# Block 0 in another order, weight stores held back or put off, squares written elsewhere, in an eight-core hybrid decoder block

## Chip, cores and metric

One Trainium2 chip, eight cores, one program on each; no core talks to another. Each core computes two of the sixteen sequences. The metric is device time in microseconds (us) of the slowest core. A profiled execution gives the span of each core, from its first to its last instruction, and the rows shown below are of the slowest one, core 6.

## What is computed

One layer on the residual stream `h` (16 meta tokens ahead of 2048 tokens, 1024 wide), cut from the reference to what matters:

```python
u = rms_norm(h, norm_mix_g) @ w_in                  # 2576 columns
c_val, c_gate, q, k, v, g, gate_lr = split(u)       # 512, 512, 256, 256, 512, 512, 16
y_conv = silu(layer_norm(causal_depthwise_conv31(c_val * sigmoid(c_gate))))
log_a  = log_sigmoid(gate_lr @ w_gate2 + gate_b) / 16         # decay of each key dimension
o      = chunked_gated_linear_attention(q, k, v, log_a)       # 4 heads, chunks of 64
y_gla  = rms_norm(o per head) * silu(g)
h = h + concat(y_conv, y_gla) @ w_out
h = h + (silu(n @ w_gate) * (n @ w_up)) @ w_down,   n = rms_norm(h)   # 2816 wide
out = rms_norm(h)                                    # meta positions dropped
```

## The kernel before

A core's 4096 tokens are eight blocks of 512 (`T`), each of four token tiles of 128. Three sets of `h` tiles (`h[0..2]`, `NH`) rotate over the blocks. Each block goes through a mixer (everything up to the product with `w_out`) and a feed-forward part (FFN).

The mixer consists of units, small functions that add instructions for all engines. Part 1 of a mixer norms and transposes the four token tiles (`transp` into `xT`, on TensorE or, for blocks from 2 on, as a DMA transpose issued from ScalarE's queue, L607), computes the gated values of the four channel groups into `vT` (units c0 to c3, L706), copies `vT` sixteen times two into the tile `rep`, from which the convolution reads (L735), and the decay gate (`gate_z`, L681). Part 2 has the value tiles v (L754), the convolution (L780), layer norm (L798, `ln_apply` L923), k, q, scores, state and outputs (`o_tile`, `y_tile`), the output gates g (`gate_tile`, L1025) and the eight products with `w_out` (L1113). `ycv`, `ysq` and `yth` of the layer norm lie in `rep`, so a block's copies into `rep` come after the layer norm of the block before.

Two parts are interleaved with the FFN of an earlier block. `spread` gives each unit a due place, a share of the FFN's length: part 2 of block b+1 from 0.01 to 0.6 of FFN b (`PART2`), the second norm of b+1 from 0.69 to 0.88 (`LATE`), part 1 of block b+2 from 0.64 to 0.96 (`PART1`), the load of its tokens from 0.22 to 0.5. Block 0's mixer, and part 1 of block 1, lie ahead of the first FFN. The due places give ranks; `schedule` then plays a list schedule with a planner's costs for every instruction and transfer, and that fixes the order on each engine and each DMA-issuing queue. On the chip every queue runs in that order: an instruction that waits holds up all behind it.

Weights are 48 tiles of 128x2048, in float32 in `wpack`. The first use of a tile loads it through GpSimd's queue (`wpack`, converted to bfloat16 on the way, 1 MB read, 0.5 MB written) into a ring slot and stores it from there to `wsc` through SyncE's queue; later uses load 0.5 MB from `wsc` through SyncE's queue. There are two rings of four slots, one for the mixer and one mainly for the FFN; a slot is loaded again when its readers are done, the store among them.

```python
P.add("pool", lambda e: e.dma_start(out=dst, in_=wpack[tile]), R=after, W=[B_], dkey=f"wp{sl}")    # L425
stored.add(tile)
P.add("sp", lambda e: e.dma_start(out=wsc[tile], in_=dst), R=[B_], W=[Bwsc[tile]], dkey=f"ws{sl}") # L427
```

At the start SyncE's queue issues block 0's tokens, the norm weights and the constants (the last is `gng`); GpSimd's queue issues two gate and value tiles, the constant `wgl`, two more, then the eight token tiles of blocks 1 and 2, and after block 0's last token tile the four tiles of v and g (L487). VectorE scales four constants (L518 to L524), which wait for all constants. The sums of squares of the norms are taken on ScalarE (L571, L581, L1202); the squares themselves, which nobody reads, go to `xn_tm`, the two buffers that also hold the normed tiles on their way to the transposes.

## Time and profile before

| | |
|---|---|
| time, median of three runs | 1711.01 us (1623.04, 1711.01, 1715.51) |
| profiled execution | 1634.82 us, span of core 6 1633.3 us |
| spans of the eight cores | 1602.9 to 1633.3 us |
| busy: TensorE, VectorE, ScalarE, GpSimd | 1484.7, 796.6, 510.6, 220.5 us |
| moved | HBM read 245.24 MB, written 41.94 MB, 176 GB/s over the span |

Busy time of an engine is the time in which one of its instructions ran. The granted clock is that of TensorE, 1.00 being 2.4 GHz and half of it 1.2 GHz. The DMA share is the mean busy share of the core's sixteen DMA engines; transfers that overlap on an engine can carry it above 1.

### The profile page before, as it was taken

To read this page: it belongs to the slowest core of one execution; us is meant where nothing else is said; L and a number is where in the kernel's file an instruction comes from. 1 tells how busy PE (TensorE), PEld (TensorE's weight loads), DVE (VectorE), ACT (ScalarE), POOL (GpSimd) and SP (SyncE) were. 2 spreads that over 40 slices of the span, in tenths; PEclk is the share of its full clock that TensorE was granted. 3 is DMA by queue.
4 is the path that set the end of the run, shared out by engine and by line. 5 is a ranking of instruction groups with operands and counts; after the bars stand their busy time and mean duration, and the time that the engine had idled before them with its cause. 6 is when DMAs were issued, how large, how long until landed. Compare 5 with 4: busy or idle time off the path is not lost.

```text
span 1633.3 us, 26086 instructions; the slowest of 8 cores (1602.9 to 1633.3 us)
## 1 busy us (share of the span) xinstructions
PE 1484.7 (91%) x8066; PEld 682.2 (42%) x8066; DVE 796.6 (49%) x1685; ACT 510.6 (31%) x808; POOL 220.5 (14%) x277
## 2 busy tenths in 40 slices
PE   1688895889999998999899998999989999999994
PEld 0344442434344443444344443444444444444442
DVE  4337553532486245842476344851577344743423
ACT  2254541212533045311543135321443135221111
POOL 2023041001230013100230004000130003000000
PEclk9998998999999999999999999999999999999997
DMA  9955699999755775567735865556735665457541
GB/s 220 248 162 119 192 210 133 160 206 274 247 148 163 205 213 162 147 183 212 226 117 152 193 215 192 150 173 196 250 124 154 188 195 176 142 153 190 199 155 52
DMA packets 144055, 293.96 MB, mean 180 GB/s; under 512 B 63264, under 2 KB 80032, under 8 KB 143920
## 3 DMA queue, kind: packets, MB, share of 16 engines
q1 hardware_dynamic: 76832, 223.99, 44.3%
q0 software_dynamic: 15120, 54.60, 15.5%
q10 hardware_dynamic: 51968, 13.70, 6.6%
q8 instruction: 69, 1.13, 0.3%
q14 instruction: 66, 0.54, 0.1%
HBM read 245.24 MB, written 41.94 MB: 176 GB/s over the span
## 4 chain that ended last, share of the span: by engine, by line
PE 69%; DMA 17%; issue 4%; DVE 3%; ACT 3%; SPq 3%; ACTq 1%; POOL 0%; DVEq 0%; POOLq 0%
PE ps L613 50%; PE ps L1178 13%; DMA h<-xin 4%; DMA wring<-wpack 3%; DMA out<-h 2%; DMA xT<-xn_tm 2%; DMA wring<-wsc 2%; SPq L735 2%; DMA gng<-gla_norm_g 2%; DMA wsc<-wring 1%; PE ps L789 1%; ACTq L735 1%; PE ps L695 1%; PE ps L805 1%; DVE h L1211 1%
## 5 line engine op out<-in xcount | busy, mean ns | idle before, releaser
L613 PE MATMUL ps<-x2T,wring 128*128 128x512 bf16 x2816 | 641.1, 382 | 13.8 <-DVE ftmp L1162 12.9
L613 PEld LDWEIGHTS ps<-x2T,wring 128*128 128x128 bf16 x2816 | 273.3, 98 | 352.1 <-issue 38.3
L1178 PE MATMUL ps<-wring,actT 128*128 128x512 bf16 x1408 | 317.8, 382 | 14.6 <-DMA wring<-wsc 6.8
L1162 DVE SCALAR_TENSOR_TENSOR ftmp<-ftmp,ps 128x512 f32<-128x512 f32 x176 | 120.3, 684 | 244.5 <-ACT ftmp L1161 228.5
L1178 PEld LDWEIGHTS ps<-wring,actT 128*128 128x128 bf16 x1408 | 137.4, 98 | 187.5 <-issue 28.5
L1161 ACT ACTIVATE ftmp<-ps 128x512 f32<-128x512 f32 x176 | 104.6, 594 | 264.6 <-PE ps L613 224.3
L613 PE MATMUL ps<-xT,wring 128*128 128x512 bf16 x768 | 179.7, 386 | 6.3 <-ACT mtmp L718 4.8
L1164 DVE SCALAR_TENSOR_TENSOR actT<-ftmp,ps 128x512 bf16<-128x512 f32 x176 | 120.4, 685 | 31.9 <-PE ps L613 27.3
L613 PE MATMUL ps<-wring,xT 128*128 128x512 bf16 x512 | 123.3, 389 | 0.1
L613 PE MATMUL ps<-wring,yT 128*128 128x512 bf16 x512 | 118.3, 379 | 2.4 <-DMA wring<-wsc 2.3
L613 PEld LDWEIGHTS ps<-xT,wring 128*128 128x128 bf16 x768 | 75.6, 99 | 99.5 <-issue 13.9
L581 ACT ACTIVATE xn_tm<-h 128x1024 bf16<-128x1024 f32 x60 | 63.4, 1057 | 162.6 <-DVE h L1122 107.6
L728 DVE SCALAR_TENSOR_TENSOR vT<-mtmp,ps 128x512 bf16<-128x512 f32 x28 | 19.2, 687 | 151.0 <-PE ps L613 134.1
L742 POOL COPY vT<-vT 128x128 bf16<-128x128 bf16 x8 | 2.6, 324 | 562.6 <-DMA rep<-vT 562.6
L718 ACT ACTIVATE mtmp<-ps 128x512 f32<-128x512 f32 (+1 forms) x32 | 17.8, 556 | 190.0 <-PE ps L613 173.6
L831 DVE TENSOR_TENSOR_SCAN csb<-ones,spb 128x128 f32<-128x128 f32 x64 | 27.2, 425 | 99.5 <-ACT spb L821 94.2
L613 PEld LDWEIGHTS ps<-wring,xT 128*128 128x128 bf16 x512 | 50.4, 100 | 60.3 <-issue 5.9
L613 PEld LDWEIGHTS ps<-wring,yT 128*128 128x128 bf16 x512 | 49.4, 98 | 60.4 <-issue 3.5
L1122 DVE TENSOR_TENSOR h<-h,ps 128x512 f32<-128x512 f32 x64 | 43.9, 686 | 44.4 <-PE ps L613 42.5
L1008 POOL TENSOR_TENSOR Rbd<-S,emid 64x256 bf16<-64x256 f32 x64 | 41.1, 643 | 180.9 <-DVE S L1002 98.6
L1202 ACT ACTIVATE xn_tm<-h 128x1024 bf16<-128x1024 f32 x32 | 33.4, 1045 | 102.4 <-DVE h L1171 62.5
L1171 DVE TENSOR_TENSOR h<-h,ps 128x512 f32<-128x512 f32 x64 | 39.7, 682 | 51.8 <-PE ps L1178 51.6
(166 smaller groups left out, 1255.5 us busy)
## 6 DMA issues: line engine op xcount, KB each, us to landing
wring<-wsc SPq DMA_DIRECT2D x336, 512.0 KB, 4.9
wring<-wpack POOLq DMA_DIRECT2D x48, 512.0 KB, 10.9
wsc<-wring SPq DMA_DIRECT2D x48, 512.0 KB, 10.9
rep<-vT SPq DMA_DIRECT2D x240, 67.5 KB, 4.0
h<-xin POOLq DMA_DIRECT2D x28, 512.0 KB, 11.6
out<-h POOLq DMA_DIRECT2D x28, 512.0 KB, 7.5
h<-xin SPq DMA_DIRECT2D x4, 512.0 KB, 15.3
out<-h SPq DMA_DIRECT2D x4, 512.0 KB, 2.6
```

Of the source, the lines that this page charges most:

```text
L581: P.add("act", lambda e: e.activation(out=xn_tm[i][:], in_=ht[:], func=AF.Square, accum_out=stb[w][:, 0, slot:slot + 1]), R=[Bht], W=[Bxn[ ...
L613: ins = e.matmul(pt_ap, lhsT=lhs(kc), rhs=rhs(kc), start=(kc == 0), stop=(kc == KC - 1))
L735: P.add("act" if bi == 0 and g % 2 else "sp", lambda e, s_=s_, g=g, c0=c - 1: e.dma_start(out=rep[s_ * 32:(s_ + 1) * 32, c0:c0 + 2, g, :], ...
L831: P.add("dve", lambda e, i=i: e.tensor_tensor_scan(out=cs4[:, i, :], data0=ones[:], data1=sp4[:, i, :], initial=0.0, op0=ALU.mult, op1=ALU ...
L1008: P.add("pool", lambda e, t=t, hh=hh, rows=rows: e.tensor_tensor(out=Rbd[rows, t, :, hh, :], in0=S[rows, sl[t], :, :], in1=em2[rows, :, t] ...
L1122: P.add("dve", lambda e: e.tensor_tensor(out=hh_, in0=hh_, in1=pt[:], op=ALU.add), R=[Bpt, Bh[hs][t]], W=[Bh[hs][t]])
L1161: P.add("act", lambda e: e.activation(out=th[:], in_=pg[:], func=AF.Tanh, scale=0.5), R=[Bpg], W=[Bth])
L1162: P.add("dve", lambda e: e.scalar_tensor_tensor(out=th[:], in0=th[:], scalar=1.0, in1=pg[:], op0=ALU.add, op1=ALU.mult), R=[Bpg, Bth], W=[ ...
L1164: P.add("dve", lambda e: e.scalar_tensor_tensor(out=actT[:, j, :], in0=th[:], scalar=0.5, in1=pu[:], op0=ALU.mult, op1=ALU.mult), R=[Bpu, ...
L1171: P.add("dve", lambda e: e.tensor_tensor(out=hh_, in0=hh_, in1=ps[t][:], op=ALU.add), R=[Bps[t], Bh[hs][t]], W=[Bh[hs][t]])
L1178: ins = e.matmul(ps[t][:], lhsT=actT[:, j, t * 128:(t + 1) * 128], rhs=wd3[:, j - j0, :], start=(j == 0), stop=(j == NJ - 1))
L1202: P.add("act", lambda e: e.activation(out=xn_tm[i][:], in_=h[hs][t][:], func=AF.Square, accum_out=stf[:, 0, t:t + 1]), R=[Bh[hs][t]], W=[B ...
```

## The change

- **First loads.** The four tiles of v and g come first on GpSimd's queue, then `wgl`, the four gate and value tiles, then k and q, for which a third ring of two slots lies in `h[2][0]` and `h[2][1]`. The token tiles of block 1 wait for block 0's `vT`, those of block 2 for its keys; `gffn` and `gfin` wait for `vT` too. The stores of these ten tiles are held until the last of the loads has landed.
- **Stores.** Of the 34 FFN tiles, every second (`LATE_STORE`, 17) isn't stored at its first load; it is loaded from `wpack` a second time in FFN 1 and stored then.
- **Squares.** The sums of squares of all norms but block 0's first write their squares to `yT[:, 4:6]` (block 1's first norm: to `actT`) in place of `xn_tm`.
- **Named units.** Each unit has a name, and `ORDER` lists them. In block 0 each token tile is transposed and goes through v and g at once; decay, gate and channel groups follow; scores and states stand ahead of the convolution, outputs ahead of the layer norm's application. Blocks from 1 on keep their order, but block 1's copies into `rep` come after c3.
- **Smaller ones.** All copies into `rep` are issued by SyncE (block 0 had half of them on ScalarE's queue). Block 2's first transposes run on TensorE. The meta tile is normed after block 0's tiles. Only the last two columns of `vT` are cleared.

```diff
+NWX = 2
+LATE_STORE = frozenset(range(W_FG, N_WT, 2))
+ORDER = (("start xt0 v0 g0 xt1 v1 g1 xt2 v2 g2 xt3 v3 g3 mt vm z decay c0 c1 rep0 c2 c3 rep1 km k q",
+          "ktr sc0 kv sc1 conv0 conv1 conv2 conv3 ln o0 o1 y0 o2 y1 ln0 o3 y2 ln1 y3 ln2 ln3 "
+          "out00 out01 out02 out03 out10 out11 out12 out13"),
+         ("start xt0 xt1 xt2 xt3 c0 c1 c2 c3 rep0 rep1 z",
+          "v0 v1 v2 v3 conv0 conv1 conv2 conv3 ln k q ktr sc0 kv sc1 g0ln3 g1 o0 g2 o1 y0 g3 o2 y1 o3 y2 y3 "
+          "out00 out01 out02 out03 out10 out11 out12 out13"),
...
+        wring = wring + [h[2][i][:].bitcast(BF16) for i in range(NWX)]
-            Bw = [Buf(f"w{i}") for i in range(NW)]
+            Bw = [Buf(f"w{i}") for i in range(NW)] + Bh[2][0:NWX]
...
-            def wissue(r, n, after=()):
+            def wissue(r, n, after=(), hold=None):
...
+                    if tile in LATE_STORE and tile not in once:
+                        once.add(tile)
+                        return
                     stored.add(tile)
-                    P.add("sp", lambda e: e.dma_start(out=wsc[tile], in_=dst), R=[B_], W=[Bwsc[tile]], dkey=f"ws{sl}")
+                    def write(after=()):
+                        P.add("sp", lambda e: e.dma_start(out=wsc[tile], in_=dst), R=[B_], A=after, W=[Bwsc[tile]], dkey=f"ws{sl}")
+                    if hold is None:
+                        write()
+                    else:
+                        hold.append(write)
...
-                for n in range(2):
-                    wissue(0, n)
+                hold = []
+                for r, n in [(1, 0), (1, 1), (1, 2), (1, 3)]:
+                    wissue(r, n, hold=hold)
             cload(wgl[:], wglp_d, eng="pool")
             if wseq is not None:
-                for n in range(2, NWM):
-                    wissue(0, n)
-                for n in range(NWF):
-                    wissue(1, n, [Bh[0][3]])
+                for r, n in [(0, 0), (0, 1), (0, 2), (0, 3), (2, 0), (2, 1)]:
+                    wissue(r, n, hold=hold)
+                for write in hold:
+                    write([Bw[NW + 1]])
...
-            P.add("dve", lambda e: e.memset(vT[:], 0.0), W=Bhist + BvT)
+            P.add("dve", lambda e: e.memset(vT[:, :, 32 + T:], 0.0), W=[Bc2(0)])
...
+            def scrap(early=False):
+                if early:
+                    return actT[:, 18:20, :].rearrange("p a n -> p (a n)"), Bact[18:20]
+                return yT[:, 4:6, :].rearrange("p a n -> p (a n)"), ByTg
+
+            def norm_stat(ht, Bht, w, slot, early=False):
+                junk, Bjunk = scrap(early)
+                P.add("act", lambda e: e.activation(out=junk, in_=ht[:], func=AF.Square, accum_out=stb[w][:, 0, slot:slot + 1]),
+                      R=[Bht], W=list(Bjunk) + [Bstb[w][slot]])
...
-                        transp(xni[t], xT[:, t], BxT[t], bi > 1)
+                        transp(xni[t], xT[:, t], BxT[t], bi > 2)
...
-                                    P.add("act" if bi == 0 and g % 2 else "sp", lambda e, s_=s_, g=g, c0=c - 1: e.dma_start(
+                                P.add("sp", lambda e, s_=s_, g=g, c0=c - 1: e.dma_start(
...
-                        gain(gffn, g_ffn_d, "gf", Bq)
-                        gain(gfin, g_fin_d, "gl", Bq)
-                        wt_g["k"] = wget(W_K)
+                        gain(gffn, g_ffn_d, "gf", BvT)
+                        gain(gfin, g_fin_d, "gl", BvT)
+                        wt_g["k"] = wget(W_K, r=2)
...
-                          W=[Bh[hs][t]], dkey=f"p{hs}_{t}")
+                          A=[BvT[t]] if bi == 1 else Bk if bi == 2 else [], W=[Bh[hs][t]], dkey=f"p{hs}_{t}")
```

## Rows read from the trace of the kernel before

**Rows 1.** The page's 40 slices: tenths busy of TensorE and of the DMA engines.

```profile
PE   1688895889999998999899998999989999999994
...
DMA  9955699999755775567735865556735665457541
```

**Rows 2.** Busy time by stretch (us from the start; granted clock, DMA share and GB/s last).

```profile
0.00:60.00 60.00, 18.06 (x141) 12.78 (x142) 25.94 (x73) 18.48 (x32) 10.72 (x26) 1.00 0.97 232
...
60.00:102.00 42.00, 32.10 (x129) 13.02 (x130) 11.87 (x22) 15.23 (x25) 2.46 (x5) 0.84 0.92 235
102.00:185.00 83.00, 69.24 (x496) 35.36 (x490) 51.71 (x127) 41.60 (x59) 25.35 (x27) 0.88 0.58 146
...
180.00:246.00 66.00, 66.00 (x439) 30.40 (x438) 35.29 (x62) 34.38 (x52) 22.41 (x26) 0.99 0.83 188
246.00:300.00 54.00, 32.14 (x152) 15.00 (x150) 23.74 (x70) 8.37 (x15) 6.24 (x11) 0.81 1.17 126
300.00:393.00 93.00, 82.74 (x399) 37.60 (x397) 27.18 (x50) 15.58 (x24) 7.38 (x14) 0.96 0.96 216
```

**Rows 3.** The same by FFN pass: FFN 1 and FFN 2.

```profile
393.00:571.00 178.00, 173.74 (x944) 79.12 (x943) 96.55 (x200) 60.51 (x96) 26.30 (x28) 0.99 0.68 199
571.00:748.00 177.00, 170.92 (x933) 77.61 (x931) 94.42 (x197) 60.24 (x96) 24.70 (x30) 0.98 0.63 178
```

**Rows 4.** L425, weight loads issued at 1.6 to 3.8 us: time to landing.

```profile
L425 POOL DMA_DIRECT2D wring<-wpack x4: 546/562/677, 1.6 to 3.8; - x4
...
DMA to landing us min/median/max: 13.1/20.2/25.8
```

**Rows 5.** Transfers issued from 0 to 60 us: median time to landing.

```profile
h<-xin POOLq DMA_DIRECT2D x8, 512.0 KB, 30.0
...
gng<-gla_norm_g SPq DMA_DIRECT2D x1, 0.5 KB, 28.0
```

**Rows 6.** VectorE's timeline around the constants.

```profile
35.86 0.17 DVE L518 TENSOR_SCALAR gb<-gb 128x2 f32<-128x2 f32 x1 [7.72 <-DMA gng<-gla_norm_g]
...
42.66 1.28 DVE L574 SCALAR_TENSOR_TENSOR xn_tm<-h,stn,gmix 128x1024 bf16<-128x1024 f32 x1
```

**Rows 7.** TensorE's timeline: first convolution of block 0, first FFN matmuls.

```profile
101.88 3.64 PE L789 MATMUL ps<-rep,wcv 128*32 128x512 bf16 x64
...
185.02 10.52 PE L613 MATMUL ps<-x2T,wring 128*128 128x512 bf16 x48
```

**Rows 8.** ScalarE's timeline, copies of block 0 into `rep`.

```profile
62.91 5.90 ACTq L735 DMA_DIRECT2D rep<-vT  x8
68.96 0.60 ACT L718 ACTIVATE mtmp<-ps 128x512 f32<-128x512 f32 x1 [8.54 <-issue]
```

**Rows 9.** The page's queues: packets, MB, share of the engines' span.

```profile
q1 hardware_dynamic: 76832, 223.99, 44.3%
q0 software_dynamic: 15120, 54.60, 15.5%
```

**Rows 10.** FFN 0: ScalarE's and TensorE's timelines.

```profile
250.00 18.57 ACTq L607 DMA_TRANSPOSE xT<-xn_tm  x1
...
270.21 5.01 PE L613 MATMUL ps<-x2T,wring 128*128 128x512 bf16 x16 [10.80 <-DVE ftmp L1162]
```

**Rows 11.** Queues from 180 to 393 us; q10 carries the DMA transposes.

```profile
q1 hardware_dynamic: 7381, 22.93, 36.0%
q10 hardware_dynamic: 4224, 1.05, 13.4%
```

**Rows 12.** ScalarE, FFN 1: the last square of block 2's second norm.

```profile
525.76 1.06 ACT L581 ACTIVATE xn_tm<-h 128x1024 bf16<-128x1024 f32 x1 [3.55 <-DVE h L1122]
```

**Rows 13.** TensorE around FFN 1's end: block 3's c0 and its first convolution.

```profile
534.15 1.89 PE L613 MATMUL ps<-xT,wring 128*128 128x512 bf16 x8
...
604.42 1.91 PE L789 MATMUL ps<-rep,wcv 128*32 128x512 bf16 x32
```

**Rows 14.** SyncE, FFN 1: the second sixteen copies of block 3.

```profile
569.03 11.26 SPq L735 DMA_DIRECT2D rep<-vT  x16
```

More of the change, by code:

```diff
@@ L412, in ftm @@
                 return ftmp[i], Bft[i]
-            order, stored, loaded, freed = ([], []), set(), [0, 0], (set(), set())
-            RING = ((0, NWM), (NWM, NWF))
-            def wissue(r, n, after=()):
+            order, stored, loaded, freed, once = ([], [], []), set(), [0, 0, 0], (set(), set(), set()), set()
+            RING = ((0, NWM), (NWM, NWF), (NW, NWX))
+            def wissue(r, n, after=(), hold=None):
                 tile, sl = wseq[r][n], RING[r][0] + n % RING[r][1]
@@ L577, in norm @@
                 return i
-            def norm_stat(ht, Bht, w, slot):
-                i = nxt("xn", 2)
-                P.add("act", lambda e: e.activation(out=xn_tm[i][:], in_=ht[:], func=AF.Square, accum_out=stb[w][:, 0, slot:slot + 1]),
-                      R=[Bht], W=[Bxn[i], Bstb[w][slot]])
+            def scrap(early=False):
[6 more added lines that the diff above has]
+                      R=[Bht], W=list(Bjunk) + [Bstb[w][slot]])
             def norm_all(w):
@@ L646, in mixer @@
                 stt = {}
-                @unit(0.1)
+                @unit(0.1, "start")
                 def _():
@@ L652, in _ @@
                         P.add("pool", lambda e: e.tensor_copy(out=vT[:, :, 0:32], in_=hist0[:]), R=[Bhist0], W=Bhist)
-                    if meta:
-                        xni["m"] = norm(h[2][3], Bh[2][3], gmix, 4)
                     if bi == 0:
@@ L969, in scores @@
                             R=[pss[hh][1], Bc], W=[Bsc[pr]])
-                @unit(0.8)
+                for c in range(4):
+                    unit(1.0, f"ln{c}")(lambda c=c: ln_apply(c))
+                @unit(0.8, "sc0")
                 def _():
                     scores(0)
-                    ln_apply(1)
-                @unit(1.4)
+                    if bi:
+                        ln_apply(1)
+                @unit(1.4, "kv")
                 def _():
@@ L1200, in stat @@
                 def stat(t):
-                    i = nxt("xn", 2)
-                    P.add("act", lambda e: e.activation(out=xn_tm[i][:], in_=h[hs][t][:], func=AF.Square, accum_out=stf[:, 0, t:t + 1]),
-                          R=[Bh[hs][t]], W=[Bxn[i], Bstf[t]])
+                    junk, Bjunk = scrap()
+                    P.add("act", lambda e: e.activation(out=junk, in_=h[hs][t][:], func=AF.Square, accum_out=stf[:, 0, t:t + 1]),
+                          R=[Bh[hs][t]], W=list(Bjunk) + [Bstf[t]])
                 def rsq(t0, t1):
```

159 lines of the change are left out of this document (74 added, 85 removed), and 3 rows, old and new, of the table ORDER.

## Prediction

> **What bounds the kernel now.** I read the slices of the page first: TensorE is nine tenths busy or more nearly everywhere, except in the first three slices or so and in the seventh, and just there the DMA engines are full [rows 1]. Then the busy time by stretch. From 0 to 60 us TensorE works 18.06 us, with a DMA share of 0.97; from 60 to 102 us 32.10 of 42; from 102 to 185 us 69.24 of 83; from 180 to 246 us it never stops; from 246 to 300 us it works 32.14 of 54, with a share of 1.17 and only 126 GB/s moved; from 300 to 393 us 82.74 of 93 [rows 2]. An FFN pass after that takes 177 to 178 us with 171 to 174 busy and a share of 0.63 to 0.68 [rows 3]. So TensorE's work sets the time from 393 us on, and 41.9 + 9.9 + 13.8 us of idling lie ahead of 185 us, 21.9 + 10.3 us in FFN 0. Most of the change is aimed there. The sum is made against the profiled execution, 1634.82 us; it lies beside the lowest of the three runs shown (1623.04), and the other two, the median 1711.01 among them, stand 4.7 to 4.9% above it.
>
> **Step 1, up to the first convolution of block 0.** That starts at 101.9 us [rows 7], and by then all gate, value, v and g products of block 0 are done, 18.06 + 32.10 = 50.2 us of work [rows 2]. Before, this work had to wait for all four transposed token tiles; one of them was normed at 42.7 us only, behind the constants, which VectorE waited for until 35.9 us [rows 6]. After, v0 and g0 need one token tile and the first weights. The first four tiles on GpSimd's queue land 13.1 to 25.8 us after issues from 1.6 to 3.8 us, so at 14.7 to 29.6 us, the middle ones about 22 us [rows 4]; v needs two of them, so TensorE has work from 22 us. The next tiles follow at (29.6 - 14.7) / 3 = 5.0 us at most. From the queues: 723.6 us for 223.99 MB is 3.23 us per MB, so 1.69 us for a plain tile of 0.524 MB; the software queue's 253.2 us less 56 token and output tiles at 1.69 leaves 158 us for 48 converted tiles, 3.30 us each, as an estimate [rows 9]. The eighth tile, the last that c3 needs, then lands at 43 to 50 us, with the eight token tiles (30.0 us to landing, [rows 5]) out of its way. The constants stay late: SyncE's queue has the same transfers ahead of `gng` (28.0 us to landing [rows 5]), so the decay gate waits until about 36 us as before. If TensorE starts at 22 us and needs 50.2 us, it is done at 72; 32.10 us of that ran at a granted clock of 0.84, between the two levels of 1.2 and 2.4 GHz, and is 27.0 us of work at the full one, which gives 67. The copies into `rep` that held ScalarE for 5.9 us, and its tanh for 8.5 [rows 8], are gone from its queue. I take 67, a gain of **35 us**. Bounds: 15 us of work behind the last weight at 43 us gives 58 (gain 44); waits as before behind constants and weights give 82 (gain 20).
>
> **Step 2, the stores that were held.** Ten stores now leave SyncE's queue when the tile of q has landed: tenth tile, 29.6 + 6 x (3.3 to 5.0), 50 to 60 us. The first sixteen copies into `rep` become ready at about the same time, and all 32 stand on the same queue, also those that ScalarE issued. Ten stores are 17 us of DMA time [rows 9], at a shared rate 34; beside them run block 1's tokens and the tiles of `w_out`. Behind the waiting stores are the copies, for which the convolution waits, and block 1's gate tiles. Scores and states fill some of this. So between 0 and 25 us, taken as **8 us lost**, since k, q and scores cover 10 to 12 us of the delay.
>
> **Step 3, 102 to 185 us.** Outputs and scores ahead of the layer norm take away some of the 13.8 us of idling and of the half-speed stretches (granted 0.88) [rows 2]; the layer norm's chain through four engines remains, and the products with `w_out` still wait for it. Block 1's tokens come some 30 us later than before, which is a new wait for filler. Bounds: 10 gained, 5 lost; taken as **3 us gained**. The smaller clear of `vT` and the third ring add nothing of their own: the first lies under the wait for `gmix` and tokens, the second is in step 1.
>
> **Step 4, FFN 0.** In the stretch from 246 to 300 us ScalarE's queue hangs 18.57 us in issuing one DMA transpose; the tanh of the FFN stands behind it, and TensorE waits 10.80 us for the product of that tanh [rows 10]. These four transposes are block 2's, and they go to TensorE (four times eight small matmuls and a copy on ScalarE, some 2 us of TensorE work). The stretch loses 21.9 us to idling, and its clock of 0.81 slows the 32.14 busy ones by up to 6 us, 28 us together [rows 2]. Seventeen stores of 1.69 us, 29 us of DMA time, leave FFN 0 as well. Its other stretch at a share of 0.96 idles 11% (10.3 of 93 us), and as much (6 us) may stay in the first; 28 - 2 - 6 = 20, and 2 us from the thinner traffic after 300 us: **22 us gained**, between 10 and 30.
>
> A page speaks against this step: the Trainium skill's "Advanced Engine Details and Errata", section X-Bar Transpose (TRN2), says that transposing DMAs are as fast as regular ones. The trace says otherwise: 13.4% of 213 us for 1.05 MB is 27 us per MB, against 76.7 us for 22.93 MB, 3.3 us per MB, on SyncE's queue [rows 11]. By the page the four transposes would be 3.5 us of DMA time, and taking them away would give some 4 us in place of 22.
>
> **Step 5, FFN 1.** Here 17 tiles are converted again (3.30 in place of 1.69 us) and then stored (1.69): 17 x 3.30 = 56 us of DMA time more, on 0.68 x 178 = 121 us. That is 177 of 178 us. Prices formed so overstate FFN 0's own share a little, so I expect about 0.95. The nearest rows are the 66 us at 0.83 that lose nothing and the 93 us at 0.96 that lose 11% [rows 2]; 11% of 178 is 20 us, less the 4 that FFN 1 idles now. Lost: 0 to 16 us, or 40 if the eight DMA transposes of this pass hang ScalarE as in FFN 0. Only every second tile is converted here, so a slot comes free sooner; I take **10 us lost**.
>
> **Step 6, squares.** Off `xn_tm`, the sums of squares no longer hold the transposes' buffers. But `yT[:, 4:6]` is read by the products with `w_out`, and block b+2's squares come after these in the program, so they now wait for the last such product, in FFN 1 at about 525 us [rows 12]. From there squares, Newton steps, norms and transposes take some 20 us, to 545; c0 ran at 534 [rows 13], so c0 to c3 and the copies slip by some 11 us. The copies were all issued by 580 us and the convolution came at 604 [rows 13, 14]; the 24 us between hide it, and the down products fill TensorE meanwhile. **Nothing**, from 2 us gained to 3 lost in each of six passes; without that cover the slip would be paid each time.
>
> **The sum.** -35 + 8 - 3 - 22 + 10 = -42 us, so 1634.82 - 42 = **1593 us**, 2.6% less. With each term at its far ends: 44 - 0 + 10 + 30 - 0 + 12 is 96 us less, 20 - 25 - 5 + 10 - 40 - 18 is 58 us more; the ends don't meet all at once, and the forecast alone would be 1570 to 1615.
>
> **Rivals.** (a) The start stays bound by DMA, because the same bytes must come in: constants at 36 us and copies behind the held stores eat step 1, and 10 us are left of 30. For: the share of 0.97 up to 60 us; against: eight token tiles and two norm weights are postponed. 1634.82 - 10 - 22 + 10 = 1613 us. (b) The stall moves into FFN 1: its share becomes that of FFN 0, with eight DMA transposes in it, and it loses 35 us in place of 10. For: 177 of 178 us; against: the second product of the FFN needs no ScalarE, and the transposes come there. 1618 us. (c) The stall in FFN 0 was the queue's fullness and not the transposes, as the page would have it: step 4 gives 4, and 1611 us. (d) Slower: the squares' wait for the last `w_out` product. It decides from a slip of 24 us, where the copies come too late for the next convolution; a slip of 37 us costs 13 us in each of six passes, 78 us, and 1593 + 78 = 1671 us. Against it: such transposes would have to land as late as those of FFN 0, at shares of 0.63. (e) The start goes better than summed, with the far ends of steps 1 and 4: 1575 us.
>
> **How the numbers follow.** Chances: forecast 0.56, (e) 0.10, (a) 0.13, (b) 0.09, (c) 0.06, (d) 0.06. A change of 2%, 33 us, is about what a measurement of this kernel can tell from none: the border is 1602 us. Of the forecast's 0.56 some 0.50 lies below it, with (e) and a little of (a) 0.62 is faster; (a), (b), (c) and the rest of the forecast make 0.30 for no difference; (d) and mishaps of the order make 0.08 slower. The range from 1555 us takes in (e) and most of the far end; its upper end takes in (a) to (c), and 1593 x 1.047 = 1668, the forecast as it would stand beside the median of the runs shown.
>
> **What would show it.** Step 1: the first v product near 22 us, c3 by 67. Step 2: the wait ahead of the first convolution, put down to `rep`. Step 4: TensorE full from 240 to 300 us of the old count, no queue time of ScalarE over 2 us. Step 5: FFN 1's share and its waits for `wpack`. Step 6: the slip of c0 in FFN 2, and no wait ahead of the convolution. Wrong would be the prediction most of all if the first FFN matmul (185.0 us [rows 7]) moved by less than 15 us, or if each later pass took more than 180 us.

## The result, and the profile after

The change makes the kernel 0.8% faster, not 2.6%: the ratio of the changed kernel to the one before is 0.992 [0.989, 0.995], 1611.7 us (median of ten runs) against a forecast of 1593. Some executions of either kernel take longer, with the cores of one die at a lower granted clock, and ratios leave those out. The profiled execution of the kernel before (1634.82 us) lies some 13 us above that kernel's medians beside the experiments (1619 to 1625 us), so differences against its rows overstate a gain by about as much, and whole times are compared through ratios.

The page of the changed kernel (1608.12 us, span of core 5 1606.6 us), tenths busy of TensorE and of the DMA engines in 40 slices, as in [rows 1]:

```profile
PE   4885999989997699998999999999999989999994
...
DMA  9987689998669885468634976368734975466641
```

The dip at the seventh slice (FFN 0) is gone, and a new one stands at the thirteenth and fourteenth, 480 to 560 us, which is FFN 1. By stretch, to be held against [rows 2] and [rows 3]:

```profile
0.00:60.00 60.00, 32.28 (x168) 14.81 (x168) 26.45 (x68) 25.47 (x41) 9.38 (x23) 0.91 0.98 237
60.00:102.00 42.00, 35.10 (x291) 18.90 (x292) 25.10 (x56) 14.26 (x25) 10.43 (x15) 0.84 0.99 233
102.00:185.00 83.00, 62.50 (x359) 29.08 (x356) 45.59 (x103) 40.23 (x58) 21.82 (x24) 0.86 0.64 138
180.00:246.00 66.00, 66.00 (x434) 30.03 (x433) 34.96 (x63) 25.45 (x38) 24.32 (x29) 1.00 0.90 171
246.00:300.00 54.00, 53.67 (x289) 26.08 (x288) 34.68 (x89) 20.94 (x36) 5.70 (x11) 1.00 0.90 184
300.00:393.00 93.00, 88.22 (x526) 39.78 (x524) 32.88 (x59) 31.39 (x45) 12.68 (x22) 0.96 0.96 223
393.00:571.00 178.00, 150.07 (x718) 67.20 (x717) 76.87 (x166) 43.19 (x67) 24.75 (x31) 0.92 0.84 191
571.00:748.00 177.00, 176.54 (x970) 80.93 (x969) 92.98 (x196) 61.76 (x97) 24.88 (x30) 1.00 0.64 186
```

The stretch from 246 to 300 us went from 32 us busy to 53.67 (forecast: full). From 180 to 300 us a share of 0.90 costs TensorE next to nothing. The stretch of FFN 1, 393 to 571 us, idles 28 us, with a DMA share of only 0.84. Up to 102 us the DMA engines are as full as before, and the start is worth less than hoped. TensorE's timeline there (start, length, what, idle time before; the first row is of the kernel before, the others of the changed one):

```profile
105.83 3.64 PE L789 MATMUL ps<-rep,wcv 128*32 128x512 bf16 x64 [0.31 <-ACT rep L793]
...
17.39 3.57 PE L642 MATMUL ps<-wring,xT 128*128 128x512 bf16 x8 [3.15 <-DMA wring<-wpack]
...
75.47 1.06 PE L642 MATMUL ps<-actT,h 128*128 128x128 bf16 x16
...
95.42 5.66 PE L819 MATMUL ps<-rep,wcv 128*32 128x512 bf16 x64 [1.26 <-ACT xT L634]
...
104.57 3.64 PE L819 MATMUL ps<-rep,wcv 128*32 128x512 bf16 x64
...
163.50 1.01 PE L631 MATMUL ps<-ident,xn_tm 128*128 128x128 bf16 x8 [8.96 <-DVE xn_tm L618]
...
173.07 10.52 PE L642 MATMUL ps<-x2T,wring 128*128 128x512 bf16 x48
```

Values and gates of block 0 begin at 17.4 us and are done at 75.5 (before: 101.9). But the second half of the convolution (called the second convolution below) runs at 104.57, 1.3 us earlier than before, and the first FFN matmul at 173.07, 12.0 us earlier [rows 7].

The table that carries the rest comes from the timelines of all kernels, each on the slowest core of its profiled execution. "FFN 0" is the time from the first FFN matmul to the start of block 0's final norm, "FFN 1" from there to block 1's final norm, "later" from there to block 6's. Ratios are to the kernel before, run beside each.

| kernel | ratio [interval] | first FFN matmul | FFN 0 | FFN 1 | later |
|---|---|---|---|---|---|
| before | 1 | 185.0 | 232.0 | 179.4 | 910.6 |
| after | 0.992 [0.989, 0.995] | 173.1 | 195.7 | 216.0 | 894.9 |
| e4, all stores at first use | 0.975 [0.972, 0.978] | 172.9 | 200.6 | 179.4 | 902.6 |
| e12, 9 late stores, not 17 | 0.983 [0.977, 0.988] | 174.5 | 190.6 | 188.2 | 913.9 |
| e1, block 3 transposed on TensorE | 0.976 [0.973, 0.980] | 171.8 | 190.0 | 199.3 | 899.0 |
| e10, e1 and e4 | 0.974 [0.970, 0.978] | 174.3 | 197.4 | 176.3 | 899.2 |
| e5, block 2 transposed by DMA | 1.006 [1.003, 1.009] | 177.5 | 213.8 | 216.0 | 894.1 |
| e6, before, block 2 on TensorE | 0.985 [0.981, 0.989] | 183.0 | 198.3 | 184.3 | 902.9 |
| e19, before, 17 late stores | 1.000 [0.996, 1.004] | 184.0 | 203.4 | 214.7 | 893.9 |
| e3, squares back in `xn_tm` | 0.984 [0.980, 0.988] | 173.2 | 186.4 | 212.6 | 900.4 |
| e2, gain loads free | 0.989 [0.986, 0.993] | 171.4 | 191.2 | 216.9 | 896.5 |
| e7, stores not held | 0.989 [0.985, 0.993] | 175.7 | 189.9 | 223.1 | 885.1 |
| e14, block 1's products later | 1.001 [0.997, 1.004] | 187.5 | 190.3 | 215.7 | 896.4 |
| e16, copies on two queues | 0.997 [0.994, 1.001] | 178.9 | 188.2 | 226.8 | 890.8 |
| e20, 2.1 MB more | 0.998 [0.994, 1.001] | 181.8 | 188.5 | 216.9 | 901.0 |
| e21, 1.05 MB less | 0.987 [0.984, 0.991] | 173.0 | 189.9 | 217.2 | 893.3 |

The slowest cores of two executions differ by some 5 us in a pass, by more in the last column. One column is not scatter: FFN 1 takes 176 to 184 us with no late store, and 213 to 227 with 17 (199 where block 3 is transposed on TensorE). The traces hold all eight cores, and the mean over them is steadier; it changes some readings below:

| mean of eight cores, us | second convolution | first FFN matmul | FFN 0 | FFN 1 | later |
|---|---|---|---|---|---|
| before | 104.6 | 183.9 | 223.2 | 180.4 | 903.4 |
| after | 106.4 | 174.9 | 191.0 | 213.2 | 890.3 |
| e4 | 105.6 | 174.1 | 200.0 | 178.5 | 890.4 |
| e12 | 106.0 | 174.6 | 189.1 | 190.6 | 893.5 |
| e1 | 105.5 | 174.1 | 190.2 | 194.5 | 891.8 |
| e10 | 105.5 | 174.0 | 199.6 | 176.2 | 888.6 |
| e6 | 102.7 | 182.0 | 197.7 | 181.6 | 900.1 |
| e19 | 102.3 | 181.7 | 200.3 | 203.5 | 895.6 |
| e3 | 104.9 | 171.3 | 186.6 | 204.6 | 903.4 |
| e14 | 103.3 | 186.0 | 189.9 | 212.1 | 885.7 |
| e20 | 113.2 | 181.8 | 190.6 | 211.4 | 892.9 |
| e21 | 105.8 | 171.5 | 189.5 | 211.6 | 890.3 |
| e22 | 107.9 | 173.3 | 202.7 | 176.8 | 892.6 |

By these means the second convolution comes 1.8 us later than before, the first FFN matmul 9.0 us earlier; FFN 0 gains 32 us, FFN 1 loses 33, and the later passes gain 13.

### The profile page after: what moved, and what is told of

Same layout as the page of the kernel before. It is cut to its first block, busy times and chain, and to the rows that moved or that the text cites. A ratio compares the mean times of both kernels' runs of the same rounds, so it can differ in the third digit from the quotient of the medians.

```text
span 1606.6 us, 26266 instructions; the slowest of 8 cores (1574.1 to 1606.6 us)
## 1 busy us (share of the span) xinstructions
PE 1480.3 (92%) x8098; PEld 678.4 (42%) x8098; DVE 793.9 (49%) x1685; ACT 520.2 (32%) x812; POOL 230.0 (14%) x294
## 4 chain that ended last, share of the span: by engine, by line
PE 76%; DMA 10%; SPq 5%; issue 4%; DVE 2%; ACT 2%; POOL 0%; ACTq 0%; DVEq 0%; POOLq 0%
PE ps L642 57%; PE ps L1197 11%; SPq L768 4%; PE ps L819 3%; DMA xT<-xn_tm 3%; DMA wring<-wpack 3%; DMA wring<-wsc 2%; DMA out<-h 1%; ACT yT L610 1%; DMA wsc<-wring 1%; PE ps L724 1%; SPq L437 0%; PE ps L1086 0%; PE ps L1113 0%; PE ps L631 0%
## 5 line engine op out<-in xcount | busy, mean ns | idle before, releaser
L1197 PE MATMUL ps<-wring,actT 128*128 128x512 bf16 x1408 | 313.0, 380 | 15.0 <-DMA wring<-wpack 8.9
L1180 ACT ACTIVATE ftmp<-ps 128x512 f32<-128x512 f32 x176 | 104.9, 596 | 351.7 <-PE ps L642 338.8
L642 PE MATMUL ps<-xT,wring 128*128 128x512 bf16 x736 | 169.2, 386 | 17.5 <-DMA xT<-xn_tm 17.5
L642 PE MATMUL ps<-wring,xT 128*128 128x512 bf16 x512 | 129.2, 400 | 9.0 <-DMA wring<-wpack 7.6
L439 POOL DMA_DIRECT2D wring<-wpack x63 | 34.5, 551 | 309.6 <-PE ps L642 189.1
L745 ACT ACTIVATE mtmp<-ps 128x512 f32<-128x512 f32 (+1 forms) x32 | 17.8, 556 | 186.6 <-PE ps L642 129.4
L1221 ACT ACTIVATE yT<-h 128x1024 bf16<-128x1024 f32 x32 | 33.7, 1053 | 103.9 <-DVE h L1190 64.2
L610 ACT ACTIVATE yT<-h 128x1024 bf16<-128x1024 f32 x56 | 59.0, 1054 | 23.1 <-PE ps L642 19.6
## 6 DMA issues: line engine op xcount, KB each, us to landing
h<-xin POOLq DMA_DIRECT2D x28, 512.0 KB, 11.9
```

The lines of the kernel that those rows point to most:

```text
L610: P.add("act", lambda e: e.activation(out=junk, in_=ht[:], func=AF.Square, accum_out=stb[w][:, 0, slot:slot + 1]), R=[Bht], W=list(Bjunk) ...
L642: ins = e.matmul(pt_ap, lhsT=lhs(kc), rhs=rhs(kc), start=(kc == 0), stop=(kc == KC - 1))
L1180: P.add("act", lambda e: e.activation(out=th[:], in_=pg[:], func=AF.Tanh, scale=0.5), R=[Bpg], W=[Bth])
L1197: ins = e.matmul(ps[t][:], lhsT=actT[:, j, t * 128:(t + 1) * 128], rhs=wd3[:, j - j0, :], start=(j == 0), stop=(j == NJ - 1))
```

## Experiments on FFN 1

What stood in TensorE's way there is plain in its waits from 369 to 585 us (line waited for, total, times, longest), and in ScalarE's timeline:

```profile
PE ps L642 <- DMA xT<-xn_tm: 16.5, 1, 16.5
PE ps L1197 <- DMA wring<-wpack: 4.1, 2, 2.6
PE ps L642 <- DMA wring<-wsc: 3.3, 1, 3.3
PE ps L642 <- DMA wring<-wpack: 2.7, 1, 2.7
```

```profile
495.74 1.06 ACT L610 ACTIVATE yT<-h 128x1024 bf16<-128x1024 f32 x1
496.59 1.54 ACTq L636 DMA_TRANSPOSE xT<-xn_tm  x1
...
498.22 21.80 ACTq L636 DMA_TRANSPOSE xT<-xn_tm  x3
```

Block 3's three further transposing DMAs take ScalarE's queue 21.8 us, and TensorE waits 16.5 us for their tiles. That row runs from the start of the first issue to the end of the last, with the queue's waits between them. The issues alone and the landings of all four, in the kernel before and in the changed one, and VectorE's third norm of the changed one:

```profile
L607 ACTq DMA_TRANSPOSE xT<-xn_tm x4: 1248/1249/1367, 474.0 to 492.2; - x4
DMA to landing us min/median/max: 3.0/4.0/7.3
...
L636 ACTq DMA_TRANSPOSE xT<-xn_tm x4: 1451/1851/3822, 496.6 to 517.9; - x4
DMA to landing us min/median/max: 13.9/15.9/18.2
...
510.55 1.28 DVE L618 SCALAR_TENSOR_TENSOR xn_tm<-h,stb,gmix 128x1024 bf16<-128x1024 f32 x1 [10.58 <-DMA xT<-xn_tm]
```

An issue takes 1.5 to 3.8 us (the row gives ns); what is long is the landing, 13.9 to 18.2 us where it was 3.0 to 7.3. As `xn_tm` has two buffers, VectorE can write the third normed tile only when the first transpose has landed, so two such rounds follow each other. Theory A puts the loss down to these transposes, B to the late stores whatever the transposes do.

```diff
-transp(xni[t], xT[:, t], BxT[t], bi > 2)             # e1
+transp(xni[t], xT[:, t], BxT[t], bi > 3)
-LATE_STORE = frozenset(range(W_FG, N_WT, 2))         # e4
+LATE_STORE = frozenset()
```

> The changed kernel, but block 3's first transposes also run on TensorE. Theory A (FFN 1 loses its 36 us because block 3's DMA transposes land late on full DMA engines, and c0 of block 3 waits 16.5 us for them in TensorE's order): the wait for xT goes, the pass from the first final norm of block 0 to that of block 1 falls from 216 us to 186 to 195, and the time falls by 20 to 30 us, to a ratio of 0.975 to 0.982 against the kernel before. Rival B (FFN 1 is slow because its DMA engines are full of conversions and stores): the wait for xT is replaced by waits for weights, the pass stays above 205 us, ratio 0.987 to 0.993.

> The changed kernel, but every FFN tile is stored at its first load, so FFN 1 converts nothing. Rival B of FFN 1: DMA transposes land in 4 to 6 us there, the wait for xT goes, FFN 1 falls from 216 to 187 to 192 us; FFN 0 grows by at most 10 us if the transposes were its stall, by 20 or more if the stores were. Net 10 to 25 us less than the changed kernel in the first case (ratio 0.977 to 0.986), about the same in the second. Theory A (late squares alone): FFN 1 stays above 205 us.

e1: FFN 1 199.3 us, between the two forecasts, no wait for `xT` left, 0.976. What remains, from 362 to 561 us, are mostly weights:

```profile
PE ps L1197 <- DMA wring<-wsc: 7.5, 1, 7.5
PE ps L642 <- DMA wring<-wsc: 4.6, 2, 3.9
```

e4: 179.4 us, as before, and 0.975, though the same eight DMA transposes are in that pass; block 3's last three are then issued within 9.34 us, and the four land in

```profile
487.29 9.34 ACTq L636 DMA_TRANSPOSE xT<-xn_tm  x3
...
DMA to landing us min/median/max: 3.7/6.5/7.7
```

So the late stores are the cause, and the transposes land late because of them: of 36.6 us 16.7 go with the transposes, 20 stay without them (over eight cores 19 and 14 of 33). Then both at once (e10), and half as many late tiles:

```diff
-LATE_STORE = frozenset(range(W_FG, N_WT, 2))         # e12
+LATE_STORE = frozenset(range(W_FG, N_WT, 4))
```

> The changed kernel with block 3's transposes on TensorE and all 48 stores at the first use of a weight tile. If the two repair one and the same collision in FFN 1 (second conversions beside transposing DMAs), the second repair adds little to the first: 1575 to 1585 us, like putting back the stores alone (1583). If conversions and transposes cost apart from each other, the gains add up: 1555 to 1570 us.

> The changed kernel with every fourth FFN tile (9) left without a store at its first use in place of every second (17). If FFN 1 pays for each second conversion alike, its pass (216 us with 17 late tiles, 179 with none) takes 194 to 202 us and the kernel about 1590 to 1597. If it pays only above some load of the DMA engines, the pass takes 179 to 186 us and the kernel 1578 to 1586, as with no late tile.

e10: 0.974 and FFN 1 at 176.3 us: the two repairs are one, as its first case had it. e12: FFN 1 188.2 us, 9 us for 9 tiles against 37 for 17, between the two cases (over eight cores 12 against 35, counted from e4). The 913.9 us of its later passes belong to the profiled core: over eight cores they take 893.5, as in e4 and after. Its ratio is less good than e4's, as its passes together are (5 us longer over eight cores).

The same part alone on the kernel before:

```diff
+if tile in LATE_STORE and tile not in once:          # e19, in before's wissue
+    once.add(tile)
+    return
 stored.add(tile)
```

> The kernel before with one part of the change alone: every second FFN tile is stored only at its second load, in FFN 1. Theory (the second conversions cost FFN 1 some 36 us and give FFN 0 at most 14, where its transposing DMAs still hang): the final norm of block 0 comes 5 to 14 us earlier, FFN 1's pass takes 205 to 220 us in place of 179, and the kernel takes 15 to 30 us more than before. Rival (the loss in FFN 1 needs the change's other parts, such as the squares' wait for the last product with w_out): FFN 1's pass 179 to 195 us, and a time from 10 us less to 10 us more than before.

FFN 1 took 214.7 us, inside the theory's 205 to 220, with the squares in their old place, so most of the loss needs no other part of the change (over eight cores 23 of 33 us; the squares' new place has part of the rest, see below). But FFN 0 gained far more than its 5 to 14, and the time came out as before: that was a miss, and led back to FFN 0.

## Experiments on FFN 0

```diff
-transp(xni[t], xT[:, t], BxT[t], bi > 2)             # e5, on after
+transp(xni[t], xT[:, t], BxT[t], bi > 1)
-transp(xni[t], xT[:, t], BxT[t], bi > 1)             # e6, on before
+transp(xni[t], xT[:, t], BxT[t], bi > 2)
```

> The changed kernel with one number altered: block 2's four token tiles are transposed by DMA again, as before the change. Theory (FFN 0 gained because ScalarE's queue no longer holds those transposing DMAs): the wait of the before kernel comes back beside FFN 0, ScalarE's queue shows one of them with 10 to 20 us, the time from the final norm of block 0 to that of block 1... that is FFN 0's pass, grows by 10 to 25 us, and the kernel takes 1617 to 1630 us where the changed one takes about 1605. Rival (FFN 0 gained from the 17 stores that left it): less than 5 us longer, 1603 to 1610, and no DMA transpose over 10 us on ScalarE's queue in FFN 0.

> The kernel before with block 2's transposes on TensorE and nothing else of the change, so that every store is still made in FFN 0. Theory (transposes): FFN 0's pass is 15 to 25 us shorter than before, 1595 to 1605 us. Rival (stores): within 5 us of before. A third way, that the transfers then collide in FFN 1 all the same, where block 3's transposes are: FFN 1's pass grows by what FFN 0's lost, and the time is that of before.

e5 takes back 18 us of FFN 0's gain (213.8; 20 over eight cores), the kernel becomes 1.4% slower than the changed one, and the four transposes take 42.77 us of ScalarE's queue, the waits for landings between them included; one issue alone took 11.2 us. TensorE's wait is another one than before, though: it is for a converted weight tile, 18.1 us (185 to 391 us; 9.8 us of such waits over eight cores), and not for the tanh product.

```profile
300.69 42.77 ACTq L636 DMA_TRANSPOSE xT<-xn_tm  x4
...
L636 ACTq DMA_TRANSPOSE xT<-xn_tm x4: 1232/4514/11233, 300.7 to 342.2; - x4
DMA to landing us min/median/max: 4.5/20.1/38.2
...
PE ps L1197 <- DMA wring<-wpack: 18.3, 2, 18.1
```

e6, one number in the kernel before, gives 0.985, 24 us, more than the whole change. Before's waits for the tanh product (10.8 us the longest, [rows 10]) are gone; from 183 to 381 us all that is left is

```profile
PE ps L1178 <- DMA wring<-wpack: 3.7, 2, 3.5
PE ps L613 <- DMA wring<-wsc: 2.0, 1, 2.0
```

Rival (c), the fullness of the queues, is out as far as the size goes: the edit was worth 24 us. The Trainium skill's "Advanced Engine Details and Errata", X-Bar Transpose (TRN2), has transposing DMAs as fast as regular ones; by that the edit would have given some 4 us, an estimate, and the runs disagree. Yet e19 shows that taking away half the stores instead brings FFN 0 to 203.4 us too, with the longest issue on ScalarE's queue at 6.89 us, not 18.57. So it is the meeting of the two: DMA transposes on full engines. Either remedy helps FFN 0, and the second adds little: the kernels with TensorE's transposes take 197 to 205 us with all stores, 186 to 196 with half. Late stores then are worth about 10 us in FFN 0, and cost 37 in FFN 1 (9 and 35 over eight cores, after against e4).

## Experiments on the start

Values and gates came 26.4 us earlier, the first FFN matmul 12.0. The first suspects were waits in SyncE's and VectorE's orders: block 1's first gated value, at 107.79 us, has waited 12.02 us for the landing of `gfin`, because the gain loads count as readers of `vT`; and the ten held stores stand ahead of the copies.

```profile
107.79 0.69 DVE L755 SCALAR_TENSOR_TENSOR vT<-ftmp,ps 128x512 bf16<-128x512 f32 x1 [12.02 <-DMA gfin<-norm_final_g]
```

```diff
 op = P.add("sp", ... gain load ..., R=after, ...)     # e2
+for a in after:
+    a.rd.remove(op)
-hold = []                                             # e7
+hold = None
```

> The changed kernel, but the loads of gffn and gfin, which wait for vT, are no longer counted among vT's readers, so block 1's c0 need not wait for them to land. Theory (the start lost 12 us on VectorE, which waited for gfin with its first vT product of block 1, and the outputs of block 0 queued behind it): VectorE's 12.0 us wait for gfin goes, the idle stretch of TensorE from 118 to 140 us shrinks by 8 to 11 us, the first FFN matmul comes at 161 to 165 us in place of 173; whole time 6 to 12 us less, ratio 0.984 to 0.989. Rival (the chain of the layer norm from conv to w_out sets the start, VectorE's wait lies beside it): first FFN matmul at 170 to 173 us, ratio 0.990 to 0.994.

> The changed kernel with the stores of the first ten weight tiles issued each behind its own load, not held until all ten have been loaded. The prediction's step 2 (held stores delay the copies into rep by 8 us, 0 to 25): the first convolution starts 5 to 10 us earlier than at 95.4 us and the kernel takes about 1597. Rival (the start is bound by the loads' own bytes and SP's queue waits for the landings either way): first convolution within 3 us of 95.4, or later because the stores share the 16 engines with the loads, time 1602 to 1612.

Neither bore out its theory: e2's wait is only replaced by one for the history's copy, which itself waits for the copies into `rep`; e7's convolution starts later (101.8 us), not earlier, as its rival had it. Next, block 1's eight gate and value products, which run between the convolutions at 101 to 122 us and are missing as cover at 118 to 140, where TensorE idles 11 us:

```diff
-side(mix[1][0], 0.02, 0.98)                           # e14
+side(mix[1][0], 0.5, 0.98)
```

> The changed kernel with one number altered: part 1 of block 1 (its transposes and its eight gate and value products, some 14 us of TensorE work) is placed from 0.5 to 0.98 of the stretch behind block 0's part 1, in place of 0.02 to 0.98, so that TensorE's order has these products behind the layer norm, among the products with w_out, and not between the convolutions at 101 to 122 us. Theory (step 3's term failed because the new order uses up the cover before the layer norm's chain needs it, and the chain starts later for it): the second convolution starts right behind the first, the idle time at 118 to 140 us moves ahead or shrinks, and the first FFN matmul comes at 160 to 168 us in place of 173.1; the kernel takes 5 to 12 us less than the changed one. Rival (the chain through four engines has its own length, and all that is moved returns behind it): 171 to 176 us, and a time within 3 us of the changed one's.

This theory fell: 0.9% slower than the changed kernel. But the row ahead of the first convolution tells something. With block 1's transposes out of TensorE's way it waits 13.39 us, and starts no earlier for it:

```profile
100.12 5.43 PE L819 MATMUL ps<-rep,wcv 128*32 128x512 bf16 x64 [13.39 <-issue]
```

The profile names no releaser here, but the landings do: over eight cores the sixteenth copy, the last that the first convolution needs, lands at 96.7 us and the convolution starts at 97.5; in the changed kernel 96.2 and 97.3 (on its profiled core 95.2 and 95.42). So it waits for the copies. Their issue takes SyncE from 67.9 to 99.3 us:

```profile
67.89 9.38 SPq L768 DMA_DIRECT2D rep<-vT  x11
77.38 0.71 SPq L446 DMA_DIRECT2D wsc<-wring  x1
78.13 12.86 SPq L768 DMA_DIRECT2D rep<-vT  x10
91.10 0.54 SPq L446 DMA_DIRECT2D wsc<-wring  x1
91.69 7.57 SPq L768 DMA_DIRECT2D rep<-vT  x11
```

So e16 has half of them on ScalarE's queue, as before; e20 adds four stores that nobody needs and leaves every other instruction where it is; e21 has two stores fewer ahead of the copies.

```diff
-P.add("sp", ... copy into rep ...)                    # e16
+P.add("act" if bi == 0 and g % 2 else "sp", ... copy into rep ...)
+for i in range(4):                                    # e20, behind the held stores
+    P.add("sp", lambda e, i=i: e.dma_start(out=xtra[i], in_=wring[NW + 1][:]), ...)
-    wissue(r, n, hold=hold)                           # e21: kq is written in unit rep1
+    wissue(r, n, hold=kq if r == 2 else hold)
```

> The changed kernel with half of block 0's copies into rep issued by ScalarE again, as before the change, and nothing else. Theory (32 copies on SyncE's one queue, issued from 67.9 to 99.3 us, set the convolutions, and so the start): 16 on each queue are out by 82 to 88 us, the second convolution starts at 92 to 98 in place of 104.6, the first FFN matmul at 161 to 168 in place of 173.1, and the kernel takes 5 to 12 us less than the changed one, 1593 to 1600. Rival (the transfers themselves are slow, since the DMA engines are full from 75 to 95 us): the copies land no sooner however they are issued, the second convolution stays within 3 us of 104.6, and the time within 4 us of the changed one's; or ScalarE's own work, held by the issues, gives the time back.

> The changed kernel with four more stores of 0.5 MB each (a copy of the tile of q, which nobody reads) on SyncE's queue right behind the ten held ones; every other instruction stands in the same order. If the start is bound by the bytes that the DMA engines must move before the copies into rep have landed, 2.1 MB at 3.2 us per MB come on top: the convolutions and the first FFN matmul are 5 to 9 us later (179 to 182 in place of 173.1), and the kernel takes 5 to 9 us more. If TensorE's own order sets the start (values, gates, keys, queries and scores ahead of the convolution), the copies have slack and the first FFN matmul moves by less than 3 us.

> The changed kernel with two of the ten held stores (k and q, 1.05 MB) issued behind the copies into rep, not ahead of them; the planner orders some of block 1's products anew for it. Bytes bound the start: first FFN matmul 2 to 5 us earlier, 168 to 171. TensorE's order bounds it: within 2 us of 173.1.

e16: the copies are out at 92.3 us, not 99.3, but ScalarE, held by issues for 5 us twice, delivers its tanh late; the last values are done at 82.5 us and not 75.5, and the second convolution runs at 109.7: the second half of its rival. e20: the copies are waited for, the first FFN matmul comes 8.7 us later (181.76; over eight cores 6.9, and 2.1 MB at 3.2 us per MB are 6.7):

```profile
102.81 6.40 PE L819 MATMUL ps<-rep,wcv 128*32 128x512 bf16 x64 [9.65 <-DMA rep<-vT]
```

e21: nothing gained on the profiled core (173.03), but over eight cores the sixteenth copy lands 2.6 us sooner (93.6) and the first FFN matmul comes 3.4 us sooner (171.5), as the first case of its forecast and 1.05 MB at 3.2 us per MB would have it. In e22 against e10 the copies land no sooner and 0.7 us are gained; why is open. So bytes added are paid in full, and bytes taken away can give only a little: in the changed kernel TensorE waits 2.8 us ahead of the first convolution (mean of eight cores), in e21 still 1.2. Two chains end there within 3 us of each other: the DMA engines, full to about 95 us, with the copies last in line; and TensorE, whose keys, queries, scores and block 1 transposes stand ahead of the convolution since the new order. Taking work from TensorE there (e14) only lays the copies bare, and block 1's products, then behind the convolutions, bring the first FFN matmul 11 us later.

## Experiments on the squares, and the best kernel

```diff
-junk, Bjunk = scrap(early)                            # e3, on after: all norms; e13, on e10: block 0's second only
+i = nxt("xn", 2)
+junk, Bjunk = xn_tm[i][:], [Bxn[i]]
```

> The changed kernel, but all squares go to xn_tm again, as before the change. If the squares' wait for the last product with w_out made block 3's transposes late in FFN 1 and the idle 9 us ahead of FFN 0: the first transposes of block 3 are issued some 20 us sooner, FFN 1 loses 10 to 20 us less, the first FFN matmul comes 4 us sooner; but the waits of TensorE at the layer norm's sum of squares (3 to 5 us a pass before, none after the change) come back, 4 us in each of six passes. In sum within 10 us of the changed kernel, ratio 0.986 to 0.998. If the squares do neither, all of it stays at 0.992 and later passes stay at 183 us.

> The kernel with block 3's transposes on TensorE and all stores at first use (1579 us), and with the squares of block 0's second norm alone back in the buffers of the normed tiles. Theory (these squares wait for block 0's last product with w_out and cost some 4.5 us ahead of the first FFN matmul): 3 to 6 us less, about 1575 us, and TensorE's wait ahead of block 0's second transposes 4 to 6 us in place of 9. Rival (the buffers of the normed tiles are then late for block 1's transposes, and nothing is won): 1577 to 1582 us.

With late stores (e3) the old place is about 0.8% better (0.6% better than e2, which was run beside it). On the profiled core FFN 1 stays at 212.6 us: the wait for `xT` goes, and waits for `wring<-wsc` (11.9 us) and `wpack` (6.1) take its place. The eight cores show more. In e3 the first of block 3's four transposes is issued at 421 to 427 us, and they land within 5 to 7 us (means by core), in the changed kernel from 484 to 497 us, within 12 to 19 us. On the profiled cores the DMA share in the 10 us behind each of these issues is 0.76 to 1.02 in e3 and 1.04 to 1.38 in the changed kernel. FFN 1 is 8.6 us shorter in e3, FFN 0 4.4, the start 3.6.

The later passes pay for it: 903.4 us in e3 against 890.3, one edit apart. The four kernels with the old place take 896 to 903 us there, the sixteen with the new one (e13's among them, block 0 apart) 885 to 894. TensorE waits for `rep` behind ScalarE, in the layer norm, 13 to 15 us over these passes with the old place and not at all with the new one, which has 6 to 9 us of waits for `wsc` tiles and 1 to 4 for `xT` instead; its granted clock is 0.996 to 0.999, not 0.990 to 0.994. On the profiled cores, before from 596 to 1507 us and after from 585 to 1480:

```profile
PE ps L805 <- ACT rep L795: 18.6, 4, 4.9
...
PE ps L642 <- DMA wring<-wsc: 8.1, 4, 2.2
PE ps L1197 <- DMA wring<-wsc: 4.8, 5, 2.1
```

So the new place gains about 10 us in five later passes, and costs nearly as much in FFN 1 when stores are late. The size is rough: over eight cores the profiled executions of before, e3 and e19 are some 10 to 15 us longer than the others that their ratios rest on, that of e6 (900.1) is not.

Without late stores (e13: 0.973 [0.967, 0.980]) block 0's squares alone in the old place give nothing, though TensorE's wait ahead of the second transposes fell from 9.0 to 6.8 us.

e15 is e13 with e14's edit, e18 is e13 with e16's, e22 is e10 with e21's.

> The kernel of the run before this one with the later part 1 of block 1 as well. If the two gains at the start add up, 5 to 12 us less than that one, 1563 to 1570 us. If they are the same gain, the chain ahead of the first FFN matmul being one, 1572 to 1577 us.

> The kernel with block 3's transposes on TensorE, all stores at first use and block 0's second squares in the buffers of the normed tiles (1578 us), with half of block 0's copies on ScalarE's queue as well. By the theory of one queue 5 to 12 us less, 1566 to 1573; by its rival 1575 to 1581.

> The kernel with block 3's transposes on TensorE and all stores at first use (1579 us), with the stores of k and q behind the copies as well. Bytes bound the start: 1574 to 1577 us. Otherwise 1577 to 1582.

e15: 0.981 [0.975, 0.987], e18: 0.979 [0.974, 0.984], e22: 0.974 [0.971, 0.977]. Nothing of the start adds to e10. The best is the change with all stores at first use and blocks 2 and 3 transposed on TensorE, some 2.6% faster than before, with e4 (one edit) as good.

## Why the prediction was wrong

By the ratios, with 1622 us for the kernel before: block 2's transposes alone give 24 us (e6); the change without its late stores 41 (e4), so start and squares together 17; with them 13, so the late stores cost 28. The prediction had 22, 30 and 10 for the same three. By the profiled cores steps 1, 2 and 5 came out some 52 us worse than summed, step 3, FFN 0 and the later passes some 38 better; that the time lies within the forecast's 1570 to 1615 us is owed to this cancelling, which is luck.

- **Step 5 failed, by size.** It put FFN 1's loss at 10 us, and it was 36.6 (33 over eight cores): rival (b), which gave 35. The mechanism (second conversions on fuller engines) was right. The step priced the stretch by its DMA share, from a row in which 0.83 costs nothing and one in which 0.96 costs 11% [rows 2]; the share came out below forecast, 0.84 instead of 0.95, and the loss higher. From 369 to 585 us TensorE idles 27.9 us and works 188.1, at a granted clock of 0.94; e4's pass idles 5.3 and works 174.7, at 0.99. So 23 us are waits. Of the 13 us of longer work about half is the lower clock; the other half is more work between the two marks, 36 matmuls at some 0.18 us each (estimates from the counts and busy times in the rows below, changed kernel and e4). And the DMA transposes, which the step left at their price of before, were the longest of the waits. The step's far bound of 40 us had them hang ScalarE as in FFN 0; they did not, with issues of at most 3.8 us on this core, but their tiles landed late, and TensorE waited for those.

```profile
369.00:585.00 216.00, 188.07 (x987) 83.83 (x986) 97.02 (x204) 61.75 (x97) 31.81 (x44) 0.94 0.84 199
...
373.00:553.00 180.00, 174.69 (x951) 79.12 (x949) 95.40 (x201) 60.45 (x95) 24.53 (x29) 0.99 0.65 182
```

- **Step 2 failed next.** It counted 8 us, the queueing of the copies behind stores, and 10 to 12 us of cover. The last values came 26.4 us earlier, the second convolution 1.3: 25 us were lost between them, at the far end of its range. The copies need from 67.9 us to their last landing at 103.2, on full engines (share 0.99 from 60 to 102 us) and from one queue, and the cover it named (keys, queries, scores) is a stretch of 19.9 us on TensorE, 13.8 of them busy, that now stands ahead of the convolution. Rival (a) said 10 us would be left at the start, with DMA as the reason; 12 were (9 over eight cores).
- **Step 1** was right in kind: first products at 17.4 us (22 forecast), the last at 75.5 (67), 26 us gained within its bounds of 20 to 44. But block 1's token tiles didn't wait for block 0's `vT`, as the description of the change has it: nothing had used `vT` at that place of the program, so they were issued from 9.2 us and landed at 47.8 to 53.4, right behind the ten weight tiles (the last at 46.4), where the held stores begin (46.5).
- **Step 3** gained more than forecast: from the second convolution to the first FFN matmul 68.5 us, not 79.2, 10.7 gained for 3.
- **Step 4** held: TensorE is full from 246 to 300 us, and the edit alone is worth 24 us. It added 2 us for the 17 stores; they are worth about 10 by themselves, and far more if the transposes stay. FFN 0 as a whole gained more than forecast, 32 us over eight cores for 22.
- **Step 6** was right about the slip and its cover, but "nothing" was not the sum: the waits for `rep` in the layer norm went too, and five later passes gained some 10 us, the far end of its range. In the long FFN 1 the slip did cost: squares behind the last product with `w_out` put block 3's transposes into the fullest stretch (8.6 us, e3). Rival (d) didn't come: no convolution waits in a later pass, on any core.
- Of the two signs named for a wrong prediction, the first came true: the first FFN matmul moved by 12 us, less than 15. The second, passes over 180 us, told nothing: from final norm to final norm the passes from FFN 2 on take 182 to 185 us after and 186 to 188 before (block 6's 162 to 163 in both); the 177 to 178 us of [rows 3] was the length of windows that I had chosen.

## What to carry to other kernels

A stall where two loads meet, as DMA transposes and full engines did here, can be cured from either side, and the second cure then bought little: sum the parts of a change by what is left after the others. Work put off lands in another stage: count there what hangs in it (which queue issues, what stands behind), since the mean busy share of the DMA engines did not tell a stretch that loses nothing (0.90, FFN 0 up to 300 us) from a pass that loses a sixth (0.84, FFN 1). And read a change of a few us from all cores: here the slowest core alone hid what the squares do, made e12's later passes 20 us too long, and showed no gain for e21. When a start is moved up, follow both chains, bytes and engine, to their common consumer before crediting the earlier one.

## What the runs showed of the hardware

- Issuing one DMA transpose of a 128x1024 bf16 token tile took ScalarE's queue 1.2 to 1.4 us in the kernel before at a share of 0.68 (FFN 1), up to 18.57 us there at a share of 1.17 (FFN 0 [rows 10]), up to 11.2 us in e5's FFN 0 at 1.04.
- Landing took them 3.0 to 7.3 us in the kernel before (FFN 1), 3.7 to 7.7 in e4, 13.9 to 18.2 in the changed kernel's FFN 1, and up to 38.2 in e5's FFN 0.
- Engine time of such transposes: 7.8% of 178 us for 2.10 MB in FFN 1 before, 6.6 us per MB, against 50.3% for 28.38 MB on SyncE's queue, 3.2 us per MB; 34.0% of 70 us for 1.05 MB in e5, 23 us per MB.
- VectorE's operations on 128x4 elements took 1.14 to 1.23 us, in place of 0.16, in many cases while GpSimd ran float32 128x512 operations (115 to 127 us in the changed kernel). Two rows of VectorE's timeline:

```profile
119.88 0.16 DVE L587 TENSOR_TENSOR sto<-sto 128x4 f32<-128x4 f32 x1
...
121.94 1.22 DVE L587 TENSOR_TENSOR sto<-sto 128x4 f32<-128x4 f32 x1
```

  The first falls between two GpSimd operations, the second beside one; that GpSimd is the cause was not tried.
